# Order of two projections in the scan slots of a hybrid decoder layer

**Trace summary.** The page is one execution under the profiler, slowest core; times in us unless marked ns, Lnnn a source line. Parts: engine busy times, 40 slices in busy tenths (PEclk is TensorE's granted clock), DMA queues, the critical chain, the costliest instruction groups (busy, mean ns, idle before and its releaser), DMA issues. The chain is left out here.

```text
span 2358.2 us, 35405 instructions; the slowest of 8 cores (2345.8 to 2358.2 us)
## 1 busy us (share of the span) xinstructions
PE 2027.6 (86%) x11776; PEld 992.9 (42%) x11776; DVE 1631.6 (69%) x2610; ACT 984.8 (42%) x1541; POOL 168.4 (7%) x210
## 2 busy tenths in 40 slices
PE   5775699999699999899557757999996999998994
PEld 2433344444344444444324333444443444444443
DVE  5889654446789999633558897444567999995344
ACT  3621233236645555333436213323275555552333
POOL 2000100001200000000110011000012000000000
PEclk9886799999899999999878858999997999999997
DMA  9645633103334422113355346321132443211222
GB/s 163 143 28 72 136 73 76 36 25 126 110 57 76 77 41 41 56 45 99 105 94 133 26 85 139 86 54 38 33 120 101 76 76 68 41 32 56 65 87 99
DMA packets 171859, 182.58 MB, mean 77 GB/s; under 512 B 78752, under 2 KB 123552, under 8 KB 169376
## 3 DMA queue, kind: packets, MB, share of 16 engines
q1 hardware_dynamic: 147280, 111.10, 18.0%
q0 software_dynamic: 24400, 69.21, 17.2%
HBM read 194.97 MB, written 54.51 MB: 106 GB/s over the span
## 5 line engine op out<-in xcount | busy, mean ns | idle before, releaser
L1692 PE MATMUL ps<-xb,wup 128*128 128x512 bf16 x2816 | 636.0, 385 | 31.9 <-DVE y L1778 16.4
L1778 DVE SCALAR_TENSOR_TENSOR y<-ps,spm,y 128x1023 f32<-128x1023 f32 (+1 forms) x352 | 426.7, 1274 | 13.4 <-ACT y L1729 13.2
L1692 PEld LDWEIGHTS ps<-xb,wup 128*128 128x128 bf16 x2816 | 273.5, 99 | 374.4 <-issue 71.4
L1816 PE MATMUL ps<-gb,wdn 128*128 128x512 bf16 (+1 forms) x1760 | 328.8, 349 | 13.5 <-DVE y L1778 13.5
L1193 ACT ACTIVATE th<-ps,halfb 128x512 f32<-128x512 f32 (+1 forms) x240 | 150.1, 625 | 356.4 <-PE ps L1168 351.6
L1168 PE MATMUL ps<-xb,wm 128*128 128x512 bf16 (+1 forms) x1440 | 293.5, 347 | 0.0
L1816 PEld LDWEIGHTS ps<-gb,wdn 128*128 128x128 bf16 x1760 | 158.4, 98 | 183.2 <-issue 18.7
L1205 DVE SCALAR_TENSOR_TENSOR mA<-th,ps 128x512 f32<-128x512 f32 (+1 forms) x160 | 97.3, 608 | 176.6 <-PE ps L1180 169.4
L1729 ACT ACTIVATE y<-ps,spm 128x1024 f32<-128x1024 f32 x176 | 211.1, 1219 | 0.0
L1168 PEld LDWEIGHTS ps<-xb,wm 128*128 128x128 bf16 x1440 | 130.3, 98 | 135.9
L1704 ACT ACTIVATE y<-y 128x1024 f32<-128x1024 f32 x88 | 93.2, 1059 | 122.7 <-DVE y L1785 122.7
(11 more groups left out here) (277 smaller groups left out, 2558.5 us busy)
## 6 DMA issues: line engine op xcount, KB each, us to landing
wup<-w_up POOLq DMA_DIRECT2D x44, 512.0 KB, 5.3
wm<-w_m POOLq DMA_DIRECT2D x12, 1088.0 KB, 9.3
res<-xh SPq DMA_DIRECT2D x24, 512.0 KB, 2.8
xy<-res SPq DMA_DIRECT2D x24, 512.0 KB, 5.1
wdn<-w_dn POOLq DMA_DIRECT2D x22, 512.0 KB, 7.9
res<-xy SPq DMA_DIRECT2D x18, 512.0 KB, 2.8
dz<-zst SPq DMA_DIRECT2D x16, 512.0 KB, 4.7
zf<-dz SPq DMA_DIRECT2D x16, 512.0 KB, 4.6
```

Of the source, the lines that this page charges most:

```text
L1692: x = pe.matmul(slot(nn)[:, 512 * hf:512 * hf + 512], w[:, k, j, :], xb[:, k, c0:c0 + 512], start=k == 0, stop=k == KC - 1)
L1778: tok[j] = V.ok(dve.scalar_tensor_tensor(y, slot(use + j)[:, 0:1024 - sh], taps(ch)[2 - sh], y, ALU.mult, ALU.add), tap_done if sh == 2 el ...
L1816: x = pe.matmul(pb, wdn[:, k, dc * 128:(dc + 1) * 128], gb[:, phys(k), c0:c0 + n], start=k == 0, stop=k == NPAIR - 1)
```

**Timings so far.**

| | us |
|---|---|
| median of three runs | 2396.81 |
| lowest, highest | 2358.91, 2515.44 |
| profiled execution, its own time | 2359.84 |
| its span, slowest core (5) | 2358.2 |
| PE busy | 2027.6 (86%) |
| DVE busy | 1631.6 (69%) |
| ACT busy | 984.8 (42%) |

**Computes.**

```python
proj = x @ w_in        # ssm u (512) | gmlp u (256) | gmlp v (256) | pool (512) | gate logits
# A: u -> diagonal state space scan, gelu, GLU
# B: gelu(u) * (tril(W_s) @ LN(gelu(v)) + b), in chunks of 128 positions
# C: (causal mean over 2/4/8/16 positions - token) @ w_pool * scale, in 4 channel groups
mix = (sum_i sigmoid(gate_i) * (y_i @ w_br_i)) @ w_o
x1 = LN(alpha * x + mix)
x_out = LN(alpha * x1 + ConvFFN(x1))
```

**Change tried.** GP is split: VP projects v, GP projects u. VP of tile n+1 now stands between the mix and the pooling projection on TensorE, its gelu stands ahead of the pooling's evictions on ScalarE, and the ring of banks follows this order. The projections of u stay at the end of the slot.

```diff
             if n <= 4:
                 ring += [("m", n, pq) for pq in range(2)]
+            if n <= 3:
+                ring += [("v", n + 1, j) for j in range(2 if n < 3 else 1)]
             if n <= 2:
                 ring += [("p", n + 1, ti) for ti in range(5)]
             if n <= 3:
                 ring += [("w", n, ti) for ti in range(5)]
-                ring += [("v", n + 1, j) for j in range(2 if n < 3 else 1)] + [("g", n + 1, j) for j in range(2)]
+                ring += [("g", n + 1, j) for j in range(2)]
...
-            def GP(ti):
+            def VP(ti):
                 c0, n = TILES[ti]
                 for j in range((n + 255) // 256):
...
+            def GP(ti):
                 for pq in range(2):
                     proj(w_g, pq * 128, ti, free("g", ti, pq))
...
                 if n <= 4:
                     MIX(n)
+                if n <= 3:
+                    VP(n + 1)
                 if n <= 2:
                     PP(n + 1)
...
                 if n == 4:
                     gelu_ys()
+                if n <= 3:
+                    gelus_v(n + 1)
                 if n <= 2:
                     p_evict(n + 1)
                 if n <= 3:
                     pm_evict(n)
-                    gelus(n + 1)
+                    gelus_g(n + 1)
```

More of the change, by code:

```diff
@@ L534, in pe_branches @@
             pe.wait_ge(d_wg, 16 * (l + 1))
+            VP(0)
             GP(0)
@@ L605, in u_evict, with gelus_v @@
                          u_out)
-            def gelus(n):
+            def gelus_v(n):
                 nb = 4 if n < 4 else 1
@@ L615, in gelus, with gelus_g @@
                                         AF.Gelu_apprx_tanh), v_out)
+            def gelus_g(n):
+                nb = 4 if n < 4 else 1
                 for pq in range(2):
@@ L695, in act_branches @@
             u_evict(4)
-            gelus(0)
+            gelus_v(0)
+            gelus_g(0)
             xt_evict()
```

**Outcome.** About level: a run takes 0.39% less time than it did.

Over eight runs of each kernel in turn the ratio of after to before is 0.9961, with a 95% interval of 0.9949 to 0.9972: 9 us less. The median after is 2352.47 us (lowest 2350.36), before 2364.48 us (lowest 2358.91). The ratios here leave out runs in which the cores of one die got a lower TensorE clock; the medians hold some of these, so the text goes by the ratios.

A forecast was written before the change was run, and what follows sets the result against it. The prediction took VectorE to bound the scan slots; removing its wait for v, 10 us at most, taken as 8 to 9, brings 2359 us to 2350 us. The range was 2338 to 2395 us.

The forecast's parts named there:

- VectorE bounds the slots: Slots 0 to 3 of the scan, both layers: VectorE runs scan, norm, pooling and gating almost without a gap.
- Where the wait came from: Norm statistics wait 10.4 us for v's gelu; v's matmuls stand behind the pooling projection, which waits for the gating's first addition.
- v fits into TensorE's idle stretch: After the mix, while VectorE pools: v's 3.65 us replace two pooling tiles' 3.63 us, so TensorE's work keeps its length.
- The gain, 8 to 9 us of at most 10: Scan of both layers: VectorE stops waiting for v and later steps move up; 2359 us becomes 2350 us, 0.4%.
- the room of the pooling: All five tiles behind the gating's first addition: under 14 us with eviction, within 17.5 us, some 2 us to spare.
- the way to slower that the forecast feared: Five pooling tiles run late, pooling waits some 5 us in each of six slots: about 2380 us; slower given 0.05.
- The load at the end of the stage: End of the stage: a weight load of 9.38 us, released by the last scan step, should move up too.

**Why the prediction was right, and which term was off.**

**The main cause.** VectorE bounds the scan slots, and the change removed its wait for the gelu of v: 9.7 us a core before (median of eight), none after, and the time fell by 9 us (ratio 0.9961, 0.9949 to 0.9972). When the changed kernel's norm was made to wait for half of u's projection as well, so that VectorE waited 15.4 us while TensorE and ScalarE kept their new order, it took 1.0019 of the time before (1.0006 to 1.0031); with a wait for all of that projection, 24.9 us, it took 1.0069 (1.0055 to 1.0084). Within these intervals wait and time go together at one to one.

**VectorE bounds the slots.** The forecast said so, and it held. The busy time of two slots shows it, one of before and one of after (first the stretch in us, then PE, PEld, DVE, ACT and POOL busy with instruction counts, the granted clock, the DMA share, GB/s):
```profile
1303.00:1333.00 30.00, 22.48 (x174) 11.64 (x170) 26.24 (x55) 8.95 (x17) 1.09 (x1) 0.89 0.26 27
```
```profile
1298.00:1326.00 28.00, 22.17 (x190) 12.00 (x190) 26.05 (x54) 8.59 (x16) 1.09 (x1) 0.94 0.28 29
```
VectorE is busy 26 of 30 us, then 26 of 28; TensorE 22 in both. Over the whole span TensorE leads with 86% to 69%, which says nothing of this stage. The Trainium skill, Perfetto Trace Analysis, Optimization Strategy, says that the most-contended engine can change between the regimes of a kernel, and to look for the gaps on the engine of the regime at hand; this trace agrees, with VectorE's gap as the 9 us that were to be had.

**Where the wait came from: right for five waits of six, wrong for the longest.** The forecast said that v stands behind a pooling projection that waits for the gating's first addition. On the profiled core five of the six waits arose so. The sixth, 4.92 us in slot 0 of the first layer, did not; on the eight cores it is 2.8 to 6.1 us, 4.9 in the median, half of all the waiting. These are its rows in the kernel before:
```profile
93.11 18.48 ACT L644 COPY Tt<-traw 128x1024 bf16<-128x1024 bf16 x4
...
102.44 8.14 PE L379 MATMUL ps<-xb,w_p 128*128 128x512 bf16 x32
...
112.39 2.05 ACT L637 COPY xpb<-ps 128x512 f32<-128x512 f32 x4
...
113.12 0.61 PE L379 MATMUL ps<-xb,w_p 128*128 128x128 bf16 x8 [2.54 <-ACT xpb L637]
...
115.92 4.79 PE L395 MATMUL ps<-w_g,xb 128*128 128x256 bf16 x32 [0.31 <-ACT yc L650]
...
121.63 1.41 DVE L872 BATCH_NORM_STATS2 st<-vg 128x6 f32<-128x256 f32 x4 [4.92 <-ACT vg L614]
```
Four pooling tiles run there without a break for the gating. By the trace ScalarE is busy for 18.48 us with four copies for the scan, then with the scan's results, and empties the first tile's bank only from 112.39, so the fifth tile waits 2.54 us for it, and v comes at 115.92. The move helped here too, because it also put v and its gelu ahead of the pooling's tiles and their evictions. As the forecast counted the whole wait whatever its origin, its number did not suffer; for this half of the gain that is luck.

**v fits into TensorE's idle stretch.** The forecast let v take the place of two pooling tiles ahead of the gating; v ran there and was done 14 us before it was asked for in a slot of the second layer. But the idle stretch was not needed. With v moved only ahead of the pooling's group map, behind the pooling projection, so that TensorE idled as before, the kernel took 0.9964 of the time before (0.9950 to 0.9978). It was enough to be early by the length of the wait; 2.7 us of waiting (median of eight cores) stayed, all in slot 0 of the layers.

**The gain, 8 to 9 us of at most 10.** Measured were 9. The forecast counted the wait of one core, 10.4 us, where the median of eight is 9.7. Its 2350 us stand against a median of 2352.47; its 0.4% against a measured 0.39%.

**The term that was mis-sized: the room of the pooling.** All five pooling tiles now run behind the gating's first addition. The forecast gave them 13 us plus the eviction, because it charged 3.1 us for each of the two added tiles, the mean pace of the slower stretch before. It left some 2 us to spare, where its own figures (17.5 us from the gating's addition to the pooling's first sum, less 14, less the 0.5 us of that slot's wait) give 3. The trace of after shows 9.20 us for all five and a room of 7.5 us in the slot of the second layer whose stretch starts at 1308.57. Five of the six slots have 7.0 to 7.5 us. The tiles that were added are not slow ones: only the first tile and part of the second run at a low clock, as these three windows of after show (same columns as above).
```profile
1308.57:1311.80 3.23, 3.23 (x9) 1.24 (x10) 2.92 (x5) 0.00 (x0) 0.00 (x0) 0.57 0.24 14
1309.20:1311.80 2.60, 2.60 (x7) 0.91 (x6) 2.29 (x5) 0.00 (x0) 0.00 (x0) 0.50 0.30 18
1312.20:1317.60 5.40, 5.40 (x31) 2.61 (x30) 5.23 (x16) 1.59 (x4) 0.00 (x0) 0.98 0.18 16
```
Behind 3.08 us without work the granted clock is 0.57 in the mean of the first 3.23 us, 0.50 in most of them, and 0.98 further on. The evictions of the first two tiles start 2.12 us apart, those of the next two 1.73 us each, so a further tile at the high clock costs 1.73 us. The Trainium skill, TensorE: Matmul & The Clock Gate, What's actually happening, gives two states, 1.2 GHz when idle or cold and 2.4 GHz when busy; the windows show both levels, 0.50 being the lower one.

The sixth slot, slot 0 of the first layer, has 4.0 us, and there the pooling is not one stretch. ScalarE reaches v's gelu only behind its four copies, and the tiles that need the banks of v wait for it (after, slowest core):
```profile
112.70 1.11 ACT L621 ACTIVATE vg<-ps 128x512 f32<-128x512 f32 x2
...
113.46 5.75 PE L381 MATMUL ps<-xb,w_p 128*128 128x512 bf16 x24 [2.94 <-ACT vg L621]
```
The gelu is done 4.1 us before the norm there, not 14. So the way to slower that the forecast feared, a pooling that waits, was 4.0 to 7.5 us off and not 2.

**The load at the end of the stage.** The forecast let the weight load at the end of the scan move up, and that was right: in the second layer, on the slowest core of each kernel, it starts 8.8 us earlier. It took 10.58 instead of 9.38 us, so 7.6 us arrive at the first gate matmul there (1437.33 against 1444.95).

**What to carry to other kernels.**

Look for the engine that is busy nearly all of the stage, and take from its gaps the largest gain that a change of order can bring; here 9 of the 9.7 us came. An operand that feeds it needs to be early by the length of the gap and no more, so a move by one place in the queue may do what a larger one does. Where a move turns the order of a ring of buffers, price the work that was pushed back at the clock that it will run at, and compare its end with the time at which it is asked for.

**What the runs showed of the hardware.**

Five of the six waits before followed the pace of TensorE. On the profiled core the three pooling tiles behind the gating took between 5.55 and 6.97 us for the same 24 matmuls, and the wait that followed was in each slot the length of that stretch less 5.06 or 5.07 us: 5.55 and 0.48, 6.97 and 1.91, 6.19 and 1.12 in the second layer, 6.29 and 1.22, 5.85 and 0.78 in the first. The sixth, the longest, stood behind ScalarE's copies, as the rows above show. The clock granted in the first 3.47 us of the longest stretch was 0.50, after 5.98 us in which TensorE did nothing, and 0.65 in the 3.50 us behind them; in the shortest, after 3.93 us, it was 0.56 in the first 3.46 us and 1.00 in the rest. A longer idle time did not make a longer stretch: after 9.01 us the two stretches took 6.19 and 5.85 us.
```profile
1313.83:1317.30 3.47, 3.47 (x9) 1.24 (x10) 3.16 (x5) 0.33 (x1) 0.00 (x0) 0.50 0.18 12
```
One core's wait does not stand for another's: they spread from 6.9 to 13.9 us before, for the same instructions.
